# Attention of the prompt: products of probabilities and values in four column quarters of TensorE

### What does this kernel compute?

```python
def dilated_attn_prompt(q, k, v, window, dil):
    ...
    sc = jnp.einsum('bnqrhd,bnkrhd->bnrhqk', qb, kb).astype(jnp.float32) * SCALE
    ...
    lse = jax.nn.logsumexp(sc, axis=-1)
    p = jnp.exp(sc - lse[..., None]).astype(v.dtype)
    o = jnp.einsum('bnrhqk,bnkrhd->bnqrhd', p, vb)
```

### Which lines change?

Each product of 128 queries, 128 keys and 64 columns of values becomes four, one for each 32 queries: 32 columns of the transposed probabilities are the weights, and the result goes to 32 partitions of the same PSUM columns. The values move through all four. The order of heads and key blocks, the accumulation over key blocks and all waits stay as they are.

```diff
                 for kb in range(nb):
                     k = 0 if g == 2 else 2 - nb + kb
-                    last = mm(ps[:, 3 * (n % 2), HD * head:HD * head + HD], Pt[n % 2][:, nb * sl + kb, :],
-                              vg[n % 2][:, k, HD * head:HD * head + HD], start=(kb == 0), stop=(kb == nb - 1))
+                    for rows in (slice(32 * c, 32 * c + 32) for c in range(4)):
+                        last = mm(ps[rows, 3 * (n % 2), HD * head:HD * head + HD], Pt[n % 2][:, nb * sl + kb, rows],
+                                  vg[n % 2][:, k, HD * head:HD * head + HD], start=(kb == 0), stop=(kb == nb - 1),
+                                  skip_group_check=True)
             last.then_inc(s("attn_pv"), 1)
```

### What does the profiler show before the change?

The page is one execution under the profiler, slowest core; times in us unless marked ns, Lnnn a source line. Parts: engine busy times, 40 slices in busy tenths (PEclk is TensorE's granted clock), DMA queues, the critical chain, the costliest instruction groups (busy, mean ns, idle before and its releaser), DMA issues.

```text
span 1784.9 us, 27983 instructions
## 1 busy us (share of the span) xinstructions
PE 1675.9 (94%) x11032; PEld 1511.6 (85%) x11032; DVE 1011.5 (57%) x1427; ACT 775.2 (43%) x1038; POOL 311.2 (17%) x346
## 2 busy tenths in 40 slices
PE   6999999999999999999999899699999999999980
PEld 5999988899988999989999788578888888888860
DVE  5113411167763333223564433589999899898965
ACT  6222211133333233233311122277777778787850
POOL 0000300000010112211011400013233333232310
PEclk9999999999999999999999999699999999999995
DMA  6322523212132223465843312689999999999958
GB/s 191 122 75 87 177 77 124 81 56 95 56 138 102 91 88 96 125 203 174 291 143 115 110 71 71 241 289 378 376 382 374 374 377 401 390 391 380 389 194 300
DMA packets 123930, 365.69 MB, mean 205 GB/s; under 512 B 20129, under 2 KB 80097, under 8 KB 97618
## 3 DMA queue, kind: packets, MB, share of 16 engines
q1 hardware_dynamic: 103250, 312.77, 48.3%
q0 software_dynamic: 19344, 46.99, 7.2%
q10 hardware_dynamic: 1232, 4.46, 0.6%
HBM read 330.41 MB, written 68.52 MB: 224 GB/s over the span
## 4 chain that ended last, share of the span: by engine, by line
PE 89%; DVE 5%; DMA 3%; ACT 1%; issue 1%; POOL 0%; SPq 0%; DVEq 0%; POOLq 0%; ACTq 0%
PE ps L801 15%; PE ps L803 15%; PE ps L802 15%; PE ps L1197 6%; PE ps L1199 6%; PE ps L1198 6%; PE ps L1220 3%; PE ps L1222 3%; PE ps L1221 3%; PE ps L973 2%; PE ps L948 2%; PE ps L1186 2%; DVE part L2024 1%; DMA out_y_prompt<-part 1%; PE ps L874 1%; PE ps L957 1%
## 5 line engine op out<-in xcount | busy, mean ns | idle before, releaser
L801 PE MATMUL ps<-part,part 128*128 128x256 f32 (+3 forms) x1912 | 608.9, 318 | 12.3 <-DVE part L1817 8.5
L803 PE MATMUL ps<-part,part 128*128 128x256 f32 (+3 forms) x1912 | 594.3, 311 | 0.0
L802 PE MATMUL ps<-part,part 128*128 128x256 f32 (+3 forms) x1912 | 594.1, 311 | 0.0
L2024 DVE TENSOR_TENSOR part<-part,part 128x2048 fp32r<-128x2048 f32 x192 | 438.8, 2292 | 58.5 <-ACT part L1490 54.2
L1490 ACT ACTIVATE part<-part 128x2048 fp32r<-128x2048 f32 x192 | 368.2, 1919 | 122.5 <-PE ps L1199 88.6
L801 PEld LDWEIGHTS ps<-part,part 128*128 128x128 f32 x1912 | 366.5, 192 | 21.4 <-DVE part L1817 10.4
L802 PEld LDWEIGHTS ps<-part,part 128*128 128x128 f32 x1912 | 366.9, 192 | 4.6
L803 PEld LDWEIGHTS ps<-part,part 128*128 128x128 f32 x1912 | 366.1, 191 | 5.2
L1197 PE MATMUL ps<-part,part 128*128 128x512 f32 x512 | 204.6, 400 | 5.1 <-DVE part L2030 4.0
L1199 PE MATMUL ps<-part,part 128*128 128x512 f32 x512 | 201.1, 393 | 0.0
L1198 PE MATMUL ps<-part,part 128*128 128x512 f32 x512 | 200.9, 392 | 0.0
(11 more groups left out here) (238 smaller groups left out, 1930.5 us busy)
## 6 DMA issues: line engine op xcount, KB each, us to landing
part<-w_gate SPq DMA_DIRECT2D x64, 1024.0 KB, 7.8
part<-w_up SPq DMA_DIRECT2D x64, 1024.0 KB, 7.2
part<-w_down SPq DMA_DIRECT2D x64, 1024.0 KB, 7.1
part<-w_in SPq DMA_DIRECT2D x25, 1024.0 KB, 5.5
part<-x_prompt SPq DMA_DIRECT2D x16, 512.0 KB, 3.6
part<-expert_out_scratch SPq DMA_DIRECT2D x8, 1024.0 KB, 6.8
gate_scratch<-part POOLq DMA_DIRECT2D x32, 192.0 KB, 3.1
part<-gate_scratch SPq DMA_DIRECT2D x4, 1088.0 KB, 7.5
```

The source lines that it names most:

```text
L801: mm(out, lhs[0](k), rhs[0](k), start=(k == 0), stop=False)
L802: mm(out, lhs[0](k), rhs[1](k), start=False, stop=False)
L803: last = mm(out, lhs[1](k), rhs[0](k), start=False, stop=(k == n - 1))
L2024: tt(elo[:, off % NSPL, :], eraw[:, off % NRAW, :], ehi[:, off % NSPL, :].bitcast(F32), ALU.subtract)\
```

### How fast was the old version?

| | before |
|---|---|
| median of 3 runs | 1786.44 us |
| the profiled execution, its own time | 1786.94 us |
| its span in the trace | 1784.9 us |
| TensorE matmul, busy | 1675.9 us (94%) |
| TensorE weight load, busy | 1511.6 us (85%) |
| VectorE, busy | 1011.5 us (57%) |
| ScalarE, busy | 775.2 us (43%) |
| GpSimd, busy | 311.2 us (17%) |
| chain that ended last: TensorE's share | 89% |
| the same: the changed line's share | 2% |

### What happened to the run time?

The kernel now needs 0.54% less time.

The changed kernel takes 1777.18 us (median of 5 runs, 1773.85 to 1779.04) against 1786.12 us before (5 runs, 1785.33 to 1787.35): 8.9 us less, ratio 0.9946 with a 95% interval of 0.9933 to 0.996. The profiled execution of the changed kernel took 1778.9 us, its span is 1776.8 us.

What follows compares the result with a forecast made beforehand. TensorE was taken as the bound from 550 to 722 us; products falling from 30.0 to 18.8 us take 11.2 us off the path, all else staying, giving 1775.5 us, range 1772 to 1781.

Steps and rivals of the forecast that it cites:

- What bounds the stage: From 550 to 722 us: TensorE is busy for all 172.00 us, so every microsecond the changed line gives or takes moves the end.
- The products: Products on TensorE's chain, 13 units of 32 passes at 0.58 us and 11 of 64 at 1.02: 18.8 us instead of 30.0.
- Side by side: Quarter passes in the changed line: the four column quarters run at once, at 13.8 ns a pass, read from the sample stage.
- the ends of a run of quarter passes: Each unit's run of quarter passes: 0.14 us to begin, with no charge named for leaving it.
- 27 ns a pass: In-between case for the quarter passes: a quarter of 108 ns each would leave the time as it is.
- The rival: Runs of 32 or 64 passes don't overlap: 50 ns each, 1120 take 56 us, 26 us more, 1812 us; chance of slower 0.06.

### Why was the prediction right, and where it was off?

It forecast 1775.5 us in a range of 1772 to 1781, faster; 1777.18 us was measured.

**What bounds the stage.** It was said that TensorE alone sets the pace of the prompt's attention, so that what the changed line loses moves the end. That held: from 550 to 722 us TensorE is busy for all 172 us before and after.

**The products.** The forecast took the price of quarter passes from the sample stage, which issued the same shape already, and got 18.8 us for all products instead of 30.0. The trace after has 18.87 us (0.58 us for 32 passes and 1.03 us for 64). This is the main cause of the measured outcome: the products take 11.09 us less on TensorE's path (29.96 us before).

**Why quarters are cheaper.** "Side by side" was right but was only half of it. With the same quarter passes issued one quarter after the other, the kernel took 1810.37 us, 33.2 us more than the changed kernel, since a further pass next to others in its own quarter takes 56 ns and one in the round of four 14 ns. The other half is that full-width passes take longer than their columns need to move: with twice the moving columns at full width the stage stayed at 170.84 us (170.80 before), so a full pass of 111 ns is not bound by moving. That loading its 128 columns of weights binds it is argued from the records of the loads: they grow from 110 ns for 32 columns over 138 for 64 to 192 for 128, 0.85 ns a column, an estimate of 109 ns for 128. With twice the moving columns in quarters a pass went from 14 to 27 ns, so a quarter pass is bound by moving. All four quarters move at once, 4 x 14 = 56 ns for what took 111. The Trainium skill, in "TensorE: Matmul & The Clock Gate", section "LDWEIGHTS (loading the stationary operand)", gives a load as the number of weight columns divided by 1.2, in ns, which is an estimate of 107 ns for 128 columns; the trace agrees, as its load records grow by 0.85 ns a column and a full-width pass takes 111 to 112 ns with 64 and with 128 moving columns.

**The step that was mis-sized: the ends of a run of quarter passes.** The forecast charged 0.14 us once for each run, as its beginning, and nothing for leaving it. The first full-width gate product behind the quarters then took 0.36 us on the chain instead of 0.22 us on average, 3.24 us in all over 23 steps. 11.09 - 3.24 leaves 7.85 us, and the stage is shorter by 7.93 us (170.80 to 162.87). The measured 8.9 us, with an interval of 7.1 to 12.0 us from the ratio, includes this; the rest of a microsecond is less than runs differ. The time came out 1.7 us above the forecast and not 3.2, which is no merit of it: runs of the changed kernel differ by 5 us. The price could have been read before: on the chain of the kernel before, two full-width transposes behind full-width work (L989) take 0.11 us each, and the one behind the sample's product (L1023) takes 0.26 us.

```profile
735.78 0.22 PE ps L989 x2
...
736.86 0.26 PE ps L1023
```

Both ends are missing where the forecast said that 27 ns a pass would leave the time as it is. With twice the moving columns in quarters (one run) a pass did take 27 ns, and the stage took 177.81 us, 7.0 us more than before. The passes alone come to about what they cost at full width (1120 x 27 ns = 30.2 us); the rest is 24 times 0.14 us to begin and the 3.24 us behind them.

That it is the change of width, and not a burst of instructions that runs dry, was shown by issuing the products in two parts around the transposes: with bursts half as long the first gate product stayed at 0.37 us, and the kernel took 1780.27 us, 3.1 us more than the changed kernel, as much as the extra starts of quarter runs on the chain (21.98 against 18.87 us). The same split at full width left the time where it was (1787.15 us in one run, 1786.83 us unsplit). Nor is it that the last quarter passes are too short to cover the gate's first weight load: the 23 first gate products sum to 8.34 us behind passes of 14 ns, to 8.32 us behind passes of 56 ns (quarters one after the other) and to 8.34 us with twice the moving columns. The Trainium skill, in "TensorEngine Tiling (Array Packing)", section "Key Properties", says that changing the tiling mode drains the TensorE; the trace agrees, at 0.14 us to get out of the quarters, and some 0.14 us to get in. That the engine drains is the page's word for it; the runs show the time, not what happens inside.

**The other side.** The rival, runs of 32 and 64 passes that don't overlap as runs of 40 do in the sample stage, at 50 ns a pass and 1812 us, did not happen: 64 passes go at 14 ns each, as the 40 of the sample stage do. The quarters issued one after the other show what a lost overlap costs, and at 1810.37 us come close to the rival's 1812; that is in part luck, as the passes took 51.4 us, a mean of 46 ns, where it had 56, and the 3.2 us behind them were not in it.

### What carries over to other kernels?

A product with 64 moving columns and 128 weight columns in fp32 took as long here as one with 128 moving columns (111 and 112 ns a pass); splitting its queries over column groups made the moving columns the limit instead, if neighbours in program order went to different groups, and the products took 1.7 times as long as at full width if they didn't (51.4 against 30.0 us). Two halves gave nearly as much as four quarters (1777.86 and 1777.18 us; on the chain 0.97 us less gain), with half the passes. Price such a change as the passes plus both ends: each run of narrow passes between full-width work cost about 0.14 us to get in and 0.14 us to get out, so gather narrow work in one run; a unit of one key block gained only 0.84 + 0.23 - 0.58 - 0.37 = 0.12 us, one of two blocks 1.73 + 0.23 - 1.03 - 0.37 = 0.56 us.

### What did the runs show that was not expected?

- Moving is dearer than expected: with two records to a product of fp32, a further record among neighbours in its own quarter takes 56 ns for 64 moving columns. For 128 an estimate, from the 27 ns in the round of four, is 4 x 27 = 109 ns, about 0.85 ns a column.
- At full width, moving 128 columns instead of 64 was free (112 against 111 ns a pass). Weight loads run beside the passes (before, 159.65 us of loads in 172 us in which passes were running all the time), and at an estimated 109 ns a load the next one takes as long.
- The scores ahead of the transposes already cost a change of width: four transposes took 0.59 us behind scores with 64-wide outputs and 0.45 us behind full-width products. It need not be the output's width: in the steps with two key blocks the scores use 64 rows of the array and all 128 columns, and eight transposes took 1.02 us behind them and 0.88 us behind full-width products, when these were issued in two parts around the transposes:

```profile
574.01 1.03 PE ps L974 x8
575.04 0.88 PE ps L957 x8
```
